# Taking the sums of squares of chunks 0 to 6 ahead of those of the last chunk, in one accumulation group for all token columns

**Trace summary.** The page is one execution under the profiler, slowest core; times in us unless marked ns, Lnnn a source line. Parts: engine busy times, 40 slices in busy tenths (PEclk is TensorE's granted clock), DMA queues, the critical chain, the costliest instruction groups (busy, mean ns, idle before and its releaser), DMA issues.

```text
span 3159.6 us, 53226 instructions
## 1 busy us (share of the span) xinstructions
PE 2978.8 (94%) x21942; PEld 2577.3 (82%) x21942; DVE 1331.0 (42%) x2474; ACT 1133.8 (36%) x1729; POOL 1594.3 (50%) x1239
## 2 busy tenths in 40 slices
PE   6999999999998999998999988899998999999998
PEld 4787778878886777776788875899987998987898
DVE  3222346756655221233313356424445552445551
ACT  2221223334432211222212136333534664544663
POOL 1444434321113444443444534788744688744686
PEclk8999999999998999999999989999999999999999
DMA  7434332210002434433432320355432444441453
GB/s 307 174 124 162 130 105 94 80 55 2 3 3 80 160 122 165 151 132 136 140 119 96 112 80 14 133 180 180 174 134 81 147 170 163 161 146 67 147 173 133
DMA packets 58913, 389.87 MB, mean 123 GB/s; under 512 B 6480, under 2 KB 7760, under 8 KB 21360
## 3 DMA queue, kind: packets, MB, share of 16 engines
q1 hardware_dynamic: 49472, 322.07, 29.1%
q10 hardware_dynamic: 9072, 64.12, 5.8%
q0 software_dynamic: 192, 1.18, 0.1%
HBM read 386.29 MB, written 1.05 MB: 123 GB/s over the span
## 4 chain that ended last, share of the span: by engine, by line
PE 61%; POOL 19%; issue 13%; DVE 4%; ACT 2%; DMA 0%; POOLq 0%; ACTq 0%; DVEq 0%
POOL ring_lo L2622 19%; PE bank L649 16%; PE bank L650 15%; PE bank L651 15%; PE bank L683 2%; PE bank L1245 1%; PE bank L1256 1%; PE bank L973 1%; PE bank L938 1%; DVE core L2525 1%; PE bank L985 0%; ACT w_hi L1405 0%; DVE core L2469 0%; POOL core L2695 0%; PE bank L1266 0%
## 5 line engine op out<-in xcount | busy, mean ns | idle before, releaser
L2622 POOL TENSOR_TENSOR ring_lo<-ring,w_hi 128x512 fp32r<-128x512 f32 (+1 forms) x832 | 1095.3, 1348 | 1121.4 <-ACT w_hi L1405 1121.1
L651 PE MATMUL bank<-h_hi,ring_lo 128*128 128x256 f32 (+1 forms) x3384 | 1117.5, 330 | 0.0
L649 PE MATMUL bank<-h_hi,w_hi 128*128 128x512 f32 (+1 forms) x2448 | 863.3, 353 | 52.7 <-POOL ring_lo L2622 32.7
L650 PE MATMUL bank<-h_lo,w_hi 128*128 128x512 f32 (+1 forms) x2448 | 851.6, 348 | 0.0
L651 PEld LDWEIGHTS bank<-h_hi,ring_lo 128*128 128x128 f32 x3384 | 652.8, 193 | 58.6 <-issue 0.3
L649 PEld LDWEIGHTS bank<-h_hi,w_hi 128*128 128x128 f32 x2448 | 471.8, 193 | 133.0 <-issue 51.4
L1405 ACT ACTIVATE w_hi<-ring 128x2048 fp32r<-128x2048 f32 (+2 forms) x226 | 395.2, 1749 | 441.1 <-PE bank L651 367.5
L650 PEld LDWEIGHTS bank<-h_lo,w_hi 128*128 128x128 f32 x2448 | 472.7, 193 | 53.7
L651 PE MATMUL bank<-hid_r,ring_lo 128*128 128x256 f32 (+1 forms) x1088 | 364.2, 335 | 0.0
L2034 DVE SCALAR_TENSOR_TENSOR core<-core,bank 128x512 f32<-128x512 f32 (+1 forms) x88 | 54.6, 621 | 627.5 <-ACT core L1474 627.5
L649 PE MATMUL bank<-hid_r,w_hi 128*128 128x512 f32 (+1 forms) x808 | 288.4, 357 | 2.3 <-POOL ring_lo L2622 2.3
(11 more groups left out here) (415 smaller groups left out, 4304.9 us busy)
## 6 DMA issues: line engine op xcount, KB each, us to landing
ring<-w SPq DMA_DIRECT2D x88, 1024.0 KB, 4.8
zbuf<-ada_later ACTq DMA_DIRECT2D x60, 1024.0 KB, 4.8
ring<-up SPq DMA_DIRECT2D x48, 1024.0 KB, 4.8
ring<-w SPq DMA_DIRECT2D x64, 704.0 KB, 4.1
ring<-mla_in SPq DMA_DIRECT2D x24, 1024.0 KB, 4.8
ring<-down SPq DMA_DIRECT2D x32, 768.0 KB, 4.2
ring<-dn_in SPq DMA_DIRECT2D x16, 1024.0 KB, 4.8
ring<-ada SPq DMA_DIRECT2D x12, 1024.0 KB, 9.8
```

The source lines that it names most:

```text
L649: pe.matmul(out, a[0], b[0], start=start, stop=False)
L650: pe.matmul(out, a[0], b[1], start=False, stop=False)
L651: return pe.matmul(out, a[1], b[0], start=False, stop=stop)
L2622: ins = pool.tensor_tensor(like(ring_lo[:, r, a:b], part), like(ring[:, r, a:b], part), part.bitcast(F32), ALU.subtract)
```

**Timings so far.**

| what | value |
|---|---|
| time, median of 3 runs (lowest to highest) | 3170.01 us (3164.61 to 3183.21) |
| span of the profiled execution | 3159.6 us |
| TensorE (PE) busy | 2978.8 us, 94% |
| GpSimd (POOL) busy | 1594.3 us, 50% |
| VectorE (DVE) busy | 1331.0 us, 42% |
| ScalarE (ACT) busy | 1133.8 us, 36% |
| chain that ended last: PE, POOL, issue, DVE, ACT | 61%, 19%, 13%, 4%, 2% |
| L668 matmuls over the whole span | 88 instructions, 13.41 us busy |

**Reference program.**

```python
def _rms_norm(x, gain):
    xf = x.astype(jnp.float32)
    y = xf * lax.rsqrt(jnp.mean(xf * xf, axis=-1, keepdims=True) + EPS)
    return (y * gain.astype(jnp.float32)).astype(x.dtype)

def _modulated_norm(h, gain, shift, scale):
    return _rms_norm(h, gain) * (1.0 + scale) + shift
```

**Change tried.** The wait for the squares is split. Before, TensorE waited for both arrays, then went through the token columns with two matmuls for each. Now it waits for `sq_acc`, makes the first matmul of every column, then waits for `sq_one` and makes the second of every column. The start flag is set on the first matmul of all alone, the stop flag on the last alone.

```diff
             def square_sums(k, t0):
 
-                pe.wait_ge(sq_done, 2 * k + 2)
-                for tc in range(t0 // P, T // P):
-                    for part, v in enumerate((sq_acc, sq_one[:, (DC - 1) % 2, :])):
+                for part, v in enumerate((sq_acc, sq_one[:, (DC - 1) % 2, :])):
+                    pe.wait_ge(sq_done, 2 * k + 1 + part)
+                    for tc in range(t0 // P, T // P):
                         mm = pe.matmul(psum[STAT][:, tc:tc + 1], v[:, tc * P:(tc + 1) * P], ones[:, 0:1],
-                                       start=(part == 0), stop=(part == 1))
+                                       start=(part == 0 and tc == t0 // P), stop=(part == 1 and tc == T // P - 1))
                 mm.then_inc(stat_done, 1)
```

**Estimate beforehand.** The prediction took each norm's own chain, with TensorE waiting for VectorE's last square, as the bound. Gains of 1.3, 1.8, 1.0, 1.0 and 0.2 us made 5.3 us, 0.17%, hence 3165 us, range 3157 to 3174 us.

**Effect.** The kernel now needs 0.50% less time.

| | before | after |
|---|---|---|
| median of 11 runs each (lowest to highest), us | 3173.22 (3164.61 to 3183.34) | 3156.0 (3152.77 to 3164.88) |
| ratio after to before, 95% interval | | 0.9950 (0.9931 to 0.9968) |
| span of the profiled execution, us | 3159.6 | 3154.2 |

The change makes the kernel faster by 0.5%, 16 us, with an interval of 10 to 22 us. The two profiled executions lie only 5.4 us apart: the one of before was shorter than all 11 timed runs of that kernel.

The account below looks back on a forecast made before the run.

Parts of the forecast that it names:

- What bounds the kernel at a norm: At each norm only its own chain runs; half of the sums moves into TensorE's idle time, shortening the norm by that half.
- The terms norm by norm: Gains forecast at the second to sixth norm: 1.3, 1.8, 1.0, 1.0 and 0.2 us; the last could partly vanish.
- The first norm: At the first norm the sums stand among other products and nobody waits for them; nothing was counted.
- The clock: Work put into TensorE's gap may keep it faster or move the slow part onto the products: 2 us either way.
- The size of the whole: Over the whole kernel the norms' gains together make 5.3 us, 0.17%, giving 3165 us.
- The strongest way to the other side: More first products behind each norm run at the lower clock, some 4 us in each of five norms, ending about 3185 us.

Follow-up runs that it names:

- second trace of before: The kernel before, run and profiled again with no edit: ratio 0.9988 (0.9972 to 1.0004) to the kernel before, median 3166.87 us, profiled span 3164.0 us.

**Why the prediction was right in its mechanism and too small in its size.**

**What bounds the kernel at a norm.** I said that only the norm's own chain runs there and that half of the sums can go into TensorE's idle time. Right. With the change's order and flags but a wait for both arrays the ratio was 1.0002; with early sums in the first five norms alone it was 0.9959, in the sixth alone 1.0003. At the first norm the split wait had nothing to hold (see the paragraph on it below). The main cause of the measured gain is therefore the early start of the sums on chunks 0 to 6 in the second to fifth norm. It closes the gap in TensorE's products there by 1.3, 1.6, 1.3 and 1.1 us, the same within 0.3 us in each of three traces. How those 5 us become 11 to 16 us of the whole is shown only in part (last paragraphs of this section).

**The terms norm by norm.** I had 1.3, 1.8, 1.0, 1.0 and 0.2 us, 5.3 in all; the traces show 1.3, 1.6, 1.3, 1.1 and 0, 5.2 in all. The second norm came as worked out: the root began when ScalarE's table load was over. The Trainium skill, ScalarE: Activation LUTs, section "What ACT_TABLE_LOAD costs", has that load at about 1283 ns; the trace agrees, with 1.28 us. I had said that the sum of chunks 0 to 6 lay ready for most of TensorE's idle time; at the third norm that was wrong. In the kernel before the sum was done there at 1010.81 us and TensorE took up both at 1012.37, so it lay ready for only 1.56 of the 4.00 us:

```profile
1010.12 0.69 DVE L1977 TENSOR_TENSOR core<-core 128x512 f32<-128x512 f32 x1
```

The early half was therefore not quite done when the last square was, and some 0.2 us of the 1.8 was lost. At the fourth the four transposes behind the sums also ran faster, 0.65 us instead of 0.99. At the sixth the 0.2 us vanished as I had allowed: its first product waited 3.0 us for GpSimd's low part, after as before.

**The first norm.** I counted nothing there, because nobody waits for those sums. In the kernel after, the last square of that norm had ended at 21.3 us, and TensorE came to the sums at 27.40 us and made all 16 without a wait, so splitting the wait could do nothing. Yet the traces differ there. The 1001st matmul of TensorE (the sums left out) started at 208.2 to 209.4 us in the three traces with early sums in the second to fifth norm, and at 209.9 to 213.9 us in the six without, 2.6 us later in the mean. Kernels that are the same there already lie 4 us apart, so I take this for chance; no run shows it.

**The clock.** For TensorE's speed I allowed 2 us either way. At the fourth norm it was a gain: the granted clock over 58 us from the norm on, in the kernel before and in the kernel after, by windows (us, busy time and count of each engine, granted clock, DMA share, GB/s):

```profile
1420.00:1478.00 58.00, 48.45 (x234) 37.11 (x233) 22.45 (x48) 16.66 (x25) 18.68 (x15) 0.88 0.40 146
```

```profile
1418.00:1476.00 58.00, 50.33 (x244) 38.94 (x243) 24.72 (x51) 17.82 (x25) 19.83 (x16) 0.91 0.43 157
```

As the lower level is half of the upper, 0.91 against 0.88 is 0.03 x 58 / 0.5 = 3.5 us less at 1.2 GHz and more at 2.4 GHz. It stands at 0.88 in four of the five traces with the usual number of sums and none of them early there, at 0.85 in the fifth, and at 0.91 in all three with them, and it adds 1.1 us to the 1.3 of the gap. In both kernels there are two stretches at the lower clock. The first, at the gap, was 6.8 us in both. The second was 6.8 us before and 3.4 us after, in windows of the kernel before and of the kernel after:

```profile
1427.80:1434.60 6.80, 3.83 (x11) 2.87 (x10) 5.72 (x15) 3.41 (x8) 0.00 (x0) 0.50 0.03 13
1434.60:1448.20 13.60, 10.75 (x58) 7.85 (x56) 9.15 (x21) 9.35 (x13) 3.87 (x4) 1.00 0.25 84
1448.20:1455.00 6.80, 5.39 (x13) 4.25 (x14) 1.59 (x2) 0.00 (x0) 6.67 (x5) 0.50 0.34 143
```

```profile
1426.60:1433.30 6.70, 5.00 (x12) 3.96 (x13) 6.45 (x18) 4.16 (x10) 0.00 (x0) 0.50 0.01 2
1447.00:1450.40 3.40, 3.40 (x10) 2.63 (x9) 1.03 (x1) 0.00 (x0) 3.40 (x4) 0.50 0.44 181
```

What went before the second one is a wait of TensorE for GpSimd's low part of the weights, before and after (us in total, times, longest):

```profile
PE bank L649 <- POOL ring_lo L2622: 4.3, 1, 4.3
```

```profile
PE bank L649 <- POOL ring_lo L2622: 3.2, 1, 3.2
```

So the clock's gain came some 25 us after the gap's beginning, once this wait had become 1.1 us shorter. With the first half of the sums made once more in the gap and all the sums left in the chain, the clock stayed at 0.88, so the busier gap doesn't do it; that the shorter chain does is what is left, and no run tests it by itself. The Trainium skill, TensorE: Matmul & The Clock Gate, Part 1, says that the clock is halved after an idle stretch and comes back after steady work; the trace agrees here, with 0.50 from 1427.80 us on, inside the gap, and 1.00 from 1434.60 us on. At the second norm the clock took back 0.6 of the 1.3 us. With all this the gap and 250 products of the four norms shorten by 6.5 us.

**The size of the whole, the step that failed.** "Together that is 5.3 us, 0.17%" was to be the whole effect, and 3165 us the time. Measured were 16 us in the first comparison (ratio 0.9950), 11 in a second one of the same two kernels (0.9966) and 13 with early sums in the first five norms alone (0.9959). The measured 3156.0 us lies 1 us under the lower end of my range, 3157. Of these 11 to 16 us the traces place 6.5 at the four norms. The other 4.5 to 9.5 us I had put at nothing, and they stay without a cause that was shown:

- That a microsecond of gap costs much more than itself is excluded for a gap made longer: with the sums of those norms made three times the gaps grew by 27.9 us in the trace, the gaps with 250 products behind each by 29.8 us, and the time by 22 us (13 to 31). A gap made shorter was not tested beyond the change itself.
- The rest of the kernel differs by 5 us and more between executions of the same code. Mean granted clock over whole executions was 0.9694 in 117 executions with no early sums there and 0.9717 in 35 with them. By that the kernels with early sums spent some 14 us less at the lower clock, more than the four norms account for; whether the change causes that, and where, the traces don't tell.
- Part of the spread are single stalls of VectorE (below): in 3 of 6 traces with no early sums in the second to fifth norm, in none of 3 with them. Too few to call it an effect, and one of the three cost the kernel nothing. Long executions were not gone with early sums, though rarer than those of the kernel before on the same chip: in the second comparison 4 of 12 lay more than 12 us above the fastest, against 21 of 29.

A plain error of mine was also to read 3170 us as the kernel's level. It was a median of 3 runs that spread over 19 us; 11 runs gave 3173.

**The strongest way to the other side**, lower clock behind each norm at 4 us each, did not happen: over the 250 products behind a norm the clock never took back more than 0.8 us.

**What to carry to other kernels.**

Where a reduction's partial result is ready before its last addend and the engine that finishes it idles, take the ready part first: it is worth the time of that part on the chain, less what another wait (here a table load, or another engine's weights) still holds. Read the gain at the places of the change in several traces: two spans of a kernel whose executions spread over 20 us say nothing about 5 us. Filling an idle gap without shortening the chain brought nothing here (a ratio of 1.0002, 0.9983 to 1.0021).

This kernel also made its columns, which all lie in one PSUM bank, one accumulation group with a single start flag. The Trainium skill, PSUM — Partial Sum Buffer, section "The four PSUM rules", says that two accumulation groups open at once in one bank can't both clear its marks of what has been written (by which a matmul adds or overwrites), since the second clears those of the first. With a start flag for each column, four groups would be open at once in this order. No run here shows what four start flags would do in this order; the new order with the single flag, without the early start, cost and brought nothing (1.0002, 0.9984 to 1.0020).

**What the runs showed of the hardware that I had not expected.**

VectorE can stand still for a dozen microseconds beside GpSimd. The timeline of the kernel before with the first half of the sums made once more in the idle gap, VectorE and then GpSimd:

```profile
2120.20 0.42 DVE L2039 SCALAR_TENSOR_TENSOR core<-core,bank 128x256 f32<-128x256 f32 x1
2120.79 12.34 DVE L2043 CAST hid_r<-core 128x256 f32 x1 [0.17 <-DVE core L2039]
2133.36 0.43 DVE L2044 TENSOR_TENSOR hid_r<-core,hid_r 128x256 f32 x1 [0.24 <-DVE hid_r L2043]
```

```profile
2109.33 8.81 POOL L2625 TENSOR_TENSOR ring_lo<-ring,w_hi 128x512 fp32r<-128x512 f32 x7
2118.10 5.06 POOL L2625 TENSOR_TENSOR ring_lo<-ring,h_hi 128x512 fp32r<-128x512 f32 x4
2123.12 4.98 POOL L2625 TENSOR_TENSOR ring_lo<-ring,x_r 128x512 fp32r<-128x512 f32 x4
2128.06 4.92 POOL L2625 TENSOR_TENSOR ring_lo<-ring,w_hi 128x512 fp32r<-128x512 f32 x4
```

The same cast in the second trace of before, with GpSimd running as densely:

```profile
2121.16 1.28 DVE L2040 CAST hid_r<-core 128x256 f32 x1 [0.17 <-DVE core L2036]
```

GpSimd's subtractions ran without a break from 2109.33 to 2132.98. VectorE's cast, issued in their midst, ended at 2133.13, just behind the last; TensorE waited 8.8 us for it, and the kernel lost 11 us against the second trace of before. Of the 22 casts of this line behind 2005 us in that second trace none took longer than the 1.28 us of this row, the time of about one subtraction. With the sums made three times the same cast took 12.35 us. With early sums in the sixth norm alone a TENSOR_TENSOR of VectorE took 13.97 us at 3106.70, but the kernel lost nothing by it: TensorE's matmuls kept their distance to those of the second trace of before. No other instruction of VectorE in nine traces took over 5 us. The Trainium skill, SBUF — State Buffer, section "SBUF: two separate sides", says that the two engines take a shared pair of ports as an exclusive lock, held for one instruction; what the trace shows here is longer than that: the cast took as long as about ten instructions of 1.25 us. That the ports are the reason for it is not shown; the runs show that it ended with GpSimd's run.
